# A decoder layer on eight cores: four panels of the input projection, taken in quarters of the contraction beside the modulation's panels

**Profile.** The page is one execution under the profiler, slowest core; times in us unless marked ns, Lnnn a source line. Parts: engine busy times, 40 slices in busy tenths (PEclk is TensorE's granted clock), DMA queues, the critical chain, the costliest instruction groups (busy, mean ns, idle before and its releaser), DMA issues.

```text
span 1984.7 us, 30032 instructions; the slowest of 8 cores (1976.6 to 1984.7 us)
## 1 busy us (share of the span) xinstructions
PE 1861.2 (94%) x12348; PEld 1158.3 (58%) x12348; DVE 482.6 (24%) x996; ACT 295.2 (15%) x545; POOL 126.1 (6%) x188
## 2 busy tenths in 40 slices
PE   2469999999999999999899999999999999999996
PEld 1236665466666666665456666666666666666654
DVE  1323331052122211245401011220112320110336
ACT  4221011321111111113401100001000001001121
POOL 1110000000100001000000000000000000000000
PEclk9659999999999999999999999999999999999998
DMA  9998676384666666864056556434433444434605
GB/s 248 167 165 146 109 114 102 55 152 87 107 115 120 116 118 116 166 176 77 9 97 116 104 88 116 77 64 76 73 59 65 75 80 76 73 66 83 107 1 181
DMA packets 54406, 205.64 MB, mean 104 GB/s; under 512 B 3648, under 2 KB 6080, under 8 KB 53760
## 3 DMA queue, kind: packets, MB, share of 16 engines
q0 software_dynamic: 45824, 174.07, 51.6%
q1 hardware_dynamic: 8016, 28.73, 4.4%
q10 hardware_dynamic: 432, 0.91, 0.2%
HBM read 367.92 MB, written 9.84 MB: 190 GB/s over the span
## 4 chain that ended last, share of the span: by engine, by line
PE 90%; DMA 8%; DVE 1%; ACT 1%; issue 1%; POOL 0%; DVEq 0%; SPq 0%; ACTq 0%; POOLq 0%
PE PS L273 84%; DMA ring<-w_ada 3%; PE PS L400 3%; DMA MISC<-w_in 2%; DMA R<-xT 1%; PE PS L293 1%; DMA ring<-w_in 1%; PE PS L305 1%; DMA ring<-w_fi 0%; DVE R L1087 0%; PE PS L356 0%; PE PS L472 0%; PE PS L328 0%; PE PS L416 0%; DVE SCR L1030 0%
## 5 line engine op out<-in xcount | busy, mean ns | idle before, releaser
L273 PE MATMUL PS<-R,ring 128*128 128x363 bf16 (+2 forms) x10048 | 1573.6, 319 | 13.7 <-DMA ring<-w_fi 4.8
L273 PEld LDWEIGHTS PS<-R,ring 128*128 128x128 bf16 x10048 | 983.1, 98 | 587.7 <-issue 28.3
L1038 DVE TENSOR_TENSOR R<-PS,MISC 128x363 bf16<-128x363 f32 (+1 forms) x132 | 70.7, 536 | 576.8 <-PE PS L273 576.5
L731 ACT ACTIVATE MISC<-PS 128x363 f32<-128x363 f32 (+1 forms) x132 | 62.2, 472 | 668.7 <-PE PS L273 668.6
L960 DVE TENSOR_TENSOR R<-PS,R 128x363 f32<-128x363 f32 (+1 forms) x96 | 51.3, 534 | 288.2 <-PE PS L273 287.6
L273 PE MATMUL PS<-R 128*128 128x363 bf16 (+1 forms) x768 | 121.2, 318 | 0.0
L984 DVE SCALAR_TENSOR_TENSOR R<-PS,modT,R 128x363 f32<-128x363 f32 x128 | 76.2, 596 | 163.3 <-PE PS L273 162.1
L273 PEld LDWEIGHTS PS<-R 128*128 128x128 bf16 x768 | 75.1, 98 | 43.3
L678 ACT ACTIVATE R<-PS 128x363 f32<-128x363 f32 (+1 forms) x96 | 45.4, 473 | 307.7 <-PE PS L273 307.7
L1117 POOL DMA_DIRECT2D ring<-w_fi x44 | 31.4, 714 | 626.5 <-PE PS L273 515.9
L1117 POOL DMA_DIRECT2D ring<-w_ada x48 | 34.4, 718 | 541.5 <-PE PS L273 345.4
(11 more groups left out here) (105 smaller groups left out, 550.6 us busy)
## 6 DMA issues: line engine op xcount, KB each, us to landing
ring<-w_ada POOLq DMA_DIRECT2D x48, 1024.0 KB, 10.9
ring<-w_fi POOLq DMA_DIRECT2D x44, 1024.0 KB, 8.8
ring<-w_in POOLq DMA_DIRECT2D x35, 1024.0 KB, 11.1
R<-xT SPq DMA_DIRECT2D x4, 2180.0 KB, 24.4
R<-xT SPq DMA_DIRECT2D x8, 1088.0 KB, 38.8
ring<-w_pab POOLq DMA_DIRECT2D x16, 512.0 KB, 11.8
ring<-w_fo POOLq DMA_DIRECT2D x8, 1024.0 KB, 8.8
ring<-w_fm POOLq DMA_DIRECT2D x8, 768.0 KB, 7.0
```

The costliest lines, as they stand in the source:

```text
L273: ins = pe.matmul(PS[:, b, 0:n], lhsT=pan[:, k, i * 128:(i + 1) * 128], rhs=rhs[:, k, o0:o0 + n], start=k == 0, stop=k == nk - 1)
L731: act.activation(out=K.sg[:, j % 2, o0:o0 + n], in_=PS[:, K.bank_of[("gate", j, t)], 0:n], func=AF.Silu).then_inc(*K.evA.done(("gate", j, t)))
L1038: dve.tensor_tensor(out=K.actb[:, slot, o0:o0 + n], in0=PS[:, K.bank_of[("up", j, t)], 0:n], in1=K.sg[:, j % 2, o0:o0 + n], op=ALU.mult).t ...
```

**Starting point.**

| | us |
|---|---|
| timed executions | 1988.34, 2293.91, 2309.01 |
| profiled execution | 1986.27 |
| its span, slowest core | 1984.7 |
| TensorE matmul busy | 1861.2 (94%) |
| weight load / VectorE / ScalarE busy | 1158.3 / 482.6 / 295.2 |
| matmuls on the chain that ended last | line 273: 84% of the span |

**Task.**

```python
mod = (silu(c) @ w_ada + b_ada)            # 6 x 2048 columns per request: sh_m, sc_m, gt_m, sh_f, sc_f, gt_f
h = _rms(x, g_mix) * (1 + sc_m) + sh_m     # needs the first 4096 columns of mod
b_gate, c_gate, hc, u, v, ga, gb = split(h @ w_in)
z = c_gate * hc
ya = b_gate * causal_conv3(z)              # w_conv, with the state of the past
u = gelu(u); v = _rms(gelu(v), g_v)
yb = u * (tril(w_sg) @ v + b_sg)           # chunked spatial gate
merged = sigmoid(ga) * (ya @ w_pa) + sigmoid(gb) * (yb @ w_pb)
x = x + gt_m * (merged @ w_out)
h2 = _rms(x, g_ffn) * (1 + sc_f) + sh_f
gate, up = split(h2 @ w_ffn_in)
x = x + gt_f * ((silu(gate) * up) @ w_ffn_out)
y = _rms(x, g_final)
```

**Patch.** The panels 0 to 3 of w_in (`EARLY` names their eight halves: c_gate, hc and b_gate of the first channels) are each taken in four parts of four channel chunks. Twelve of the sixteen parts stand between the panels of w_ada, where `PARTS_AT` puts them; ScalarE copies the first part's sums from PSUM to `K.part` in SBUF, VectorE adds the next ones, and the last add goes to where the sums are used. Panel 1 has a second buffer, panels 2 and 3 have the ring's slots 2 and 3 for the stretch, and w_ada has slots 0 and 1. The order of w_in and the later panels of w_ada behind it changes slightly. In both norms the two channel sums go to two banks instead of one, one step earlier; the table of the logarithm is loaded ahead; the last 363 columns of h2 have four buffers instead of two; the last two square sums stand before most of the first gate groups; and the panel of `up` is waited for behind the gate instead of ahead of it.

```diff
+PART = 4
+PARTS_AT = {4: ((1, 0),), 5: ((2, 0),), 6: ((3, 0),), 8: ((0, 1),), 9: ((1, 1),), 10: ((2, 1),), 11: ((3, 1),),
+            12: ((0, 2),), 13: ((1, 2),), 14: ((2, 2),), 15: ((3, 2),)}
+EARLY = [(0, 0), (1, 0), (0, 1), (1, 1), (2, 0), (2, 1), (0, 2), (1, 2)]
...
-    panels = [("w_ada", p) for p in range(16)]
+    panels = [("w_ada", 0), ("w_ada", 1), ("w_ada", 2), ("w_ada", 3), ("w_in", 2), ("w_ada", 4), ("w_in", 3)]
+    panels += [("w_ada", p) for p in range(5, 16)]
+    slots = [no if what == "w_in" else no % 2 for what, no in panels]
...
+    def early_part(no, part):
+        early_panel(no)
+        channel_ready(PART * part + PART - 1)
+        for g in (2 * no, 2 * no + 1):
+            for t in range(3):
+                b = next_bank(early_name(g, part, t), K.evD if part > 0 else K.evA)
+                for k in range(PART * part, PART * part + PART):
+                    early_matmul(no, part, g, t, b, k)
...
     for p in range(16):
         ada_rows(p)
-        ada_columns(p)
-        if p > 0:
-            by_channel(p - 1)
-    by_channel(15)
+        if 1 <= p <= 4:
+            early_panel(0)
+            channel_ready(p - 1)
+            if p == 1:
+                units0 = early_units(0, 0)
+            for g, t, b in units0:
+                early_matmul(0, 0, g, t, b, p - 1)
+        for no, part in PARTS_AT.get(p, ()):
+            if p < 8:
+                ada_columns(p)
+            early_part(no, part)
+            if p >= 8:
+                ada_columns(p)
+        if p not in PARTS_AT:
+            ada_columns(p)
+    for no in range(4):
+        early_part(no, PART - 1)
...
+    def channel_sums(name):
+        pe.wait_ge(*K.dved.after(name + ("accb",)))
+        for t, bank, last in ((1, 7, reader7), (2, 6, reader6)):
+            for s, nm in last:
+                pe.wait_ge(*s.after(nm))
+            n = TT[t][1]
+            pe.matmul(PS[:, bank, 0:n], lhsT=K.onesbf[:], rhs=K.accb[:, 363 * (t - 1):363 * (t - 1) + n], start=True,
+                      stop=True).then_inc(*K.full.done(name + ("rms", t)))
+            last[:] = [(K.actd, name + ("rms", t))]
...
             if j == 0:
-                for i in range(2):
-                    group(("gate", i), K.evA, pg, i, K.h2T, KC, TT, (1, 2))
-                    square_sum(("out",), KC - 2 + i)
+                group(("gate", 0), K.evA, pg, 0, K.h2T, KC, TT, (1,))
+                square_sum(("out",), KC - 2)
+                square_sum(("out",), KC - 1)
+                group(("gate", 0), K.evA, pg, 0, K.h2T, KC, TT, (2,))
+                group(("gate", 1), K.evA, pg, 1, K.h2T, KC, TT, (1, 2))
+                n2, pu = next_panel("w_fi", j + 1)
...
+    def log_table():
+        act.activation(out=K.vsd[0:1, 15:16], in_=K.onesbf[0:1, 0:1], func=AF.Ln)
...
+    log_table()
     for m in range(KC):
+        if m == 1:
+            rstd(("out",))
         square_last(("out",), m)
-        if m == 2:
-            rstd(("out",))
...
+    def add_part(no, part):
+        for g in (2 * no, 2 * no + 1):
...
+                else:
+                    dve.tensor_tensor(out=acc, in0=PS[:, b, 0:n], in1=acc, op=ALU.add).then_inc(*K.evD.done(name))
...
+        if k >= 4:
+            dve.wait_ge(*K.actd.after(("h2", k - 4, 0)))
+        dve.tensor_tensor(out=K.tx4[:, k % 4, :], in0=K.x1[:, k, 0:363], in1=K.rstdB[:, 0:363], op=ALU.mult).then_inc(
...
-    load(4)
-    pool.dma_start(out=K.first.rearrange("p k n -> p (k n)"), in_=I["w_in"][0], max_dma_last_dim=MAXD).then_inc(*K.firsts.done("w", 16))
+    load(1)
+    load_first(0)
+    load(1)
...
+    load(1)
+    load_first(1)
     load(to_out() - n_panel[0])
```

More of the change, by code:

```diff
@@ L77 @@
     "xt0", "xt1", "xt2", "xt3", "xr0", "xr1", "xr2", "xr3", "xr4", "xr5", "xr6", "xr7", "o_cv", "o_sg", "o_y",
-    "ring0", "ring1", "ring2", "ring3", "first", "wo4", "wo5", "wo6", "wo7", "fl4", "fl5", "fl6", "fl7",
+    "ring0", "ring1", "ring2", "ring3", "first0", "first1", "wo4", "wo5", "wo6", "wo7", "fl4", "fl5", "fl6", "fl7",
 ]
@@ L133, in __init__ @@
         self.bmask = V(R1, 49424, F32, [64])[0:64]
-        self.first = V(MISC, 0, BF16, [KC, 256])
+        self.first = [V(MISC, 0, BF16, [KC, 256]), V(SCR, 0, BF16, [KC, 256])]
+        self.part = V(R1, 34880, F32, [8, TH])
         self.ya = V(R1, 34880, BF16, [8, T])
@@ L156, in __init__ @@
         self.tx = V(SCR, 0, F32, [2, 726])
+        self.tx4 = V(SCR, 0, F32, [4, 363])
         self.acc = V(MISC, 0, F32, [726])
@@ L180, in __init__ @@
         self.rings = [sigs["ring%d" % i] for i in range(NSLOT)]
-        self.firsts = sigs["first"]
+        self.firsts = [sigs["first0"], sigs["first1"]]
         self.wos = {i: sigs["wo%d" % i] for i in (4, 5, 6, 7)}
         self.fls = {i: sigs["fl%d" % i] for i in (4, 5, 6, 7)}
-        self.panels, self.ticks = panel_list()
+        self.panels, self.slots, self.ticks = panel_list()
+        self.index = {panel: i for i, panel in enumerate(self.panels)}
         self.bank_of = {}
@@ L189, in panel_view @@
         n = 128 * 256 // 16 if self.panels[i][0] == "w_pab" else 3072 if self.panels[i][0] == "w_fm" else 4096
-        return self.ring[:, i % NSLOT, 0:n].rearrange("p (k n) -> p k n", n=256)
+        return self.ring[:, self.slots[i], 0:n].rearrange("p (k n) -> p k n", n=256)
     def samples(self, ap):
@@ L213, in add @@
             ada[0] += n
-    for i in range(1, 12):
-        add("w_in", i, 1 if i in (2, 4, 5, 7, 8, 10, 11) else 0)
+    for i in range(4, 12):
+        add("w_in", i, 1 if 5 <= i <= 10 else 0)
     for i in range(12, 16):
@@ L219, in panel_list @@
     for i in range(16, 20):
-        add("w_in", i, 1 if i in (17, 19) else 0)
+        add("w_in", i, 1 if i in (16, 17, 19) else 0)
     for pp in range(8):
@@ L239, in panel_list, with z_done @@
     assert ada[0] == 48
-    return panels, ticks
+    early = len(slots)
+    slots += [i % NSLOT for i in range(len(panels) - early)]
+    return panels, slots, ticks
+def z_done(K, j):
+    return K.dved.after(("z", j)) if j < 3 else K.evD.after(("A", 1, j, 2))
 def tensor_program(pe, K):
@@ L248, in tensor_program @@
     reader7 = []
-    n_panel = [0]
     pend = []
     def next_panel(what, no):
[L254 to L257, removed]
+        i = K.index[(what, no)]
+        pe.wait_ge(*K.rings[K.slots[i]].after(i))
         return i, K.panel_view(i)
@@ L332, in tensor_program @@
     pe.wait_ge(*K.const.after("ones"))
-    pe.wait_ge(*K.p["p_a"].after("a"))
-    pe.wait_ge(*K.actd.after("csil"))
     for k in range(KC):
@@ L342, in tensor_program, with early_panel, channel_ready @@
         reader[b] = [(K.actd, "ln0")]
-    banks = []
-    def by_channel(k):
+    early = {}
+    def early_panel(no):
+        if no not in early:
+            if no < 2:
+                pe.wait_ge(*K.firsts[no].after("w"))
+                early[no] = K.first[no]
+            else:
+                n, early[no] = next_panel("w_in", no)
+                K.panel_end[n] = ("A",) + EARLY[2 * no + 1] + (2,)
+        return early[no]
+    def channel_ready(k):
         pe.wait_ge(*K.actd.after(("hT", k)))
@@ L347, in by_channel, with early_name @@
         pe.wait_ge(*K.dved.after(("hT", k)))
-        if k == 0:
-            pe.wait_ge(*K.firsts.after("w"))
-            for i in range(2):
[L351 to L359, removed]
+    def early_name(g, part, t):
+        return ("A",) + EARLY[g] + (t,) if part == PART - 1 else ("part", g, part, t)
@@ new lines, in early_units, with early_matmul @@
+    def early_units(no, part):
+        return [(g, t, next_bank(early_name(g, part, t), K.evD if part > 0 else K.evA)) for g in (2 * no, 2 * no + 1) for t in range(3)]
+    def early_matmul(no, part, g, t, b, k):
+        o0, n = TT[t] if EARLY[g][0] == 2 else TH0[t]
+        off = 2 if EARLY[g][0] == 2 else 0
+        ins = pe.matmul(PS[:, b, 0:n], lhsT=early[no][:, k, (g % 2) * 128:(g % 2) * 128 + 128], rhs=K.hT[:, k, off + o0:off + o0 + n],
+                        start=k % PART == 0, stop=k % PART == PART - 1)
+        if k % PART == PART - 1:
+            ins.then_inc(*K.full.done(early_name(g, part, t)))
@@ L361, in tensor_program @@
+    def early_part(no, part):
[6 more added lines that the diff above has]
+                    early_matmul(no, part, g, t, b, k)
+    pe.wait_ge(*K.p["p_a"].after("a"))
+    pe.wait_ge(*K.actd.after("csil"))
+    units0 = []
     for p in range(16):
@@ L362, in tensor_program @@
         ada_rows(p)
-        ada_columns(p)
-        if p > 0:
-            by_channel(p - 1)
-    by_channel(15)
-    for jp in range(4):
+        if 1 <= p <= 4:
[11 more added lines that the diff above has]
+                ada_columns(p)
@@ L370, in tensor_program @@
+        if p not in PARTS_AT:
+            ada_columns(p)
+    for no in range(4):
+        early_part(no, PART - 1)
+    for jp in range(1, 4):
         for i in range(2):
@@ L372, in tensor_program @@
             no = 3 * jp + i
-            if no > 0:
+            if no > 3:
```

(225 more changed lines are left out.)

**Forecast.** Transfers were taken to bind until the sixteenth modulation panel landed, then a full TensorE, where only waits can be saved. Gains of 7 us early and 20 late, 27 off 1988, gave 1961 us, range 1946 to 1978.

**Outcome.** The kernel now needs 1.5% less time.

The changed kernel took 1958.2 us (four executions, 1957.06 to 1959.34); the kernel before took 1986.3 and 1988.3. The ratio is 0.9854, 95% interval [0.983, 0.9877]: about 29 us, or 1.5%, less.

What follows compares the result with a forecast made beforehand.

Steps and rivals of the forecast that it cites:

- Early stretch: Until the sixteenth modulation panel and the work behind it: quarters fit under transfers, fifth panel from near 198 to about 187; gain 7 us.
- gaps in the transfers: Early, before the sixteenth modulation panel lands: two slots instead of four and quarters costing twice at half clock add 4 us.
- the work that was left behind: After the sixteenth panel's landing: last rows, a quarter, columns and channel 15 take 7.5 us, then four quarters 15.4.
- Late stretch: The two norms and the FFN's entry: about 15 us of waits saved and perhaps 5 of slower TensorE; gain 20 us.
- the price of the slow matmuls behind the waits: Late, in the norms and FFN entry: TensorE runs slower for a few microseconds behind each wait, perhaps 5 us more.
- The waits that the prediction counted: Late: second rms sums (6.5 us in two places), gate behind up panel (4.8), most of 4.6; about 15 us saved.
- The rival: Early: TensorE stays at half clock with the quarters, sixteenth panel 30 us later, about 1991 us; no chance of its own given.

**Why the prediction was right in its sum, and which terms were mis-sized.**

**The main cause.** The gain of 29 us is mostly that of the smaller waits in the two norms and at the entry of the FFN: put alone into the kernel before, they took it from 1982 to 1959 us, 23 us. The quarters, which are the larger part of the diff, gave 6 us alone (1975.9). The two add to the 29.6 us that the whole change gave in that comparison. The forecast was 1961 us, 27 less; the measured 1958.2 lies 3 us under it. That the sum came so near is in part luck: the early stretch was forecast 1 us too high and the late one 3 us too low, and the two misses partly cancel.

**Early stretch: the forecast was 7 us, the mechanism right.** The prediction said that three panels of 1 MiB, moved ahead of the sixteenth modulation panel, put its landing 19 us later, that gaps in the transfers add 4, and that TensorE saves 7 us more than these 23. The traces of the two slowest cores give each term. The sixteenth panel landed at 168.6 us instead of 145.2, 23.4 later. Most of the gaps lie between 100 and 120 us, where the transfers moved 132 GB/s instead of 165; 33 GB/s for 20 us are 0.66 MB, or 4 us of transfer. From the landing to the work that was left behind it took 7.8 us (7.5 were estimated; before it was 7.2). Before, that work was three panels of w_in with the rows of a modulation panel between them, 46.5 us; after, it was the last four quarters, 16.7 us (15.4 were forecast). So TensorE had some 29 us less to do behind the landing, the landing came 23.4 later, and the fifth panel of w_in began at 193.0 instead of 198.9, 5.9 us earlier. With one of the three transfers left out and all the work of the quarters kept, the kernel was 7.6 us faster still (compared across two chips, on which the kernel before took the same 1982 us): the transfers set this stretch. TensorE is not far behind them, though: on the slowest core it was busy until 169.2, 0.6 us past the landing.

**Late stretch: the forecast was 20 us, and 23 came; the step that failed is the price of the slow matmuls behind the waits.** The waits that the prediction counted are what went away: 6.5 us in the two norms, 4.8 for the up panel and 4.6 at the entry of the FFN, 15.9 in all, where it took about 15. For TensorE's slower run behind them it took "perhaps 5 more" in all. The chain of the kernel before shows what it cost there, behind the four waits in order of time:

```profile
918.87 4.14 PE PS L273 x16
980.40 11.71 PE PS L273 x64
1002.40 10.19 PE PS L273 x48
1932.68 4.15 PE PS L273 x16
```

Elsewhere in that chain 16 of these matmuls take 2.47 us and 48 take 7.51, so 64 take 10.0. So 1.7, 1.7, 2.7 and 1.7 us were lost, 7.7 in all, and with the waits themselves 23.6 us, which accounts for the 23 us that the mended waits gave alone. Two of the parts were put back by themselves. With the up panel waited for ahead of the gate again the kernel was 7.9 us slower, again across the two chips, with a wait of 5.9 us, and the first 48 matmuls behind it took 9.5 us instead of 7.5. With the norm's two sums in one bank again, one step later and without the early load of the logarithm's table, it was 8.6 us slower, with waits of 6.5 us in all, and the 16 matmuls behind the first wait took 3.7 us instead of 2.5. What is left of the 23, about 6 us, falls by subtraction to the four buffers and the earlier last sums at the entry of the FFN. That part was not run alone, but it fits the wait of 4.6 us and the 1.7 lost behind it in the kernel before.

These slower matmuls are a matter of TensorE's granted clock, which has two levels here, 1.2 and 2.4 GHz. In the changed kernel it was 0.50, so at the lower level, from 60 to 80 us, between waits for transfers, and 1.00, so at the higher, from 960 to 980 us, where TensorE was busy without a break. The window of 940 to 960 us, which holds one wait of 4.2 us that was left, has a mean of 0.91. In the kernel before, the window of 1000 to 1020 us, with the end of the wait of 4.8 us and the 10.19 us row above, has 0.83.

The two windows of the changed kernel:

```profile
940.00:960.00 20.00, 15.76 (x93) 9.38 (x91) 11.05 (x26) 11.10 (x17) 0.00 (x0) 0.91 0.01 1
960.00:980.00 20.00, 20.00 (x144) 12.57 (x142) 4.91 (x10) 7.75 (x15) 0.71 (x1) 1.00 0.17 27
```

The Trainium skill, "TensorE: Matmul & The Clock Gate", Part 1, "What's actually happening", says that "the default state is throttled, and activity releases the throttle"; these rows, and the 3.7 us behind a wait where 2.5 are usual, agree with that.

**The rival** was that TensorE stays at half clock under the quarters, becomes the limit and delays the sixteenth panel by 30 us. It didn't: the granted clock was 0.50 to 0.67 until 100 us, where TensorE worked 7 to 8 of 20 us, and 0.76 to 0.91 from 100 to 160 us, where it worked 14 to 16 of 20 with the quarters. Before the change the clock had been 0.50 from 100 to 140 us, where TensorE worked some 12 of 20. So the clock rose in the windows into which the work was moved.

**What to carry to other kernels.**

Work moved under a transfer-bound stretch is worth only the difference between the time that it takes behind the stretch and the transfers that it brings along: here 46.5 us of TensorE shrank to 16.7, and the three panels put the last landing 23.4 us later, gaps included, so some 6 us were left. A short wait of the engine that sets the end is worth more than its length: count the slower matmuls behind it, here 1.2 to 2.7 us for each. And a wait that stands ahead of an operand's first use (the up panel ahead of the gate) is found in the list of waits and mended by moving one line.

**What the runs showed of the hardware that was not expected.**

In the chain of the changed kernel, with two slots for the modulation's panels, a panel took 10.95 to 12.02 us from its issue to its landing from 110 us on. In the kernel before, with four slots, it took 24.23 us (the wait from 120.94), and yet the panels landed every 6.4 us there, at 165 GB/s: here the time to landing went with the number of panels in flight and was not the price of one. Two slots moved 158 to 159 GB/s from 120 to 160 us, so they nearly held the rate, as long as a slot was freed soon behind its landing. Where a quarter of 6.10 us at the lower clock (103.45 to 109.55) stood ahead of the rows that free it, the next issue came at 110.67, and between 100 and 120 us the transfers' share fell to 0.91 and they moved 132 GB/s.
